# Attention started two key sub-tiles later, and weight tiles loaded ahead of bias and cache traffic, in a hybrid decoder step

### What does this kernel compute?

```python
proj = _rms(x, g_pre) @ w_in
qa, ka, va, za, qm, km, vm, om, zm, ig, fg = jnp.split(proj, SPLIT_POINTS, axis=-1)
att, wk, wv = attend(qa, ka, va, sinks)        # window 128, ALiBi, learned sinks
a_out = att * jax.nn.silu(za)
i_pre = ig + b_gate[:M_HEADS]
logf = jax.nn.log_sigmoid(fg + b_gate[M_HEADS:])
h, C, n, m = _mlstm(qm, km * (M_HEAD_DIM ** -0.5), vm, i_pre, logf, C0, n0, m0)
m_out = jax.nn.sigmoid(om) * _rms(h, g_mh) * jax.nn.silu(zm)
y = jnp.concatenate([a_out, m_out], axis=-1) @ w_out
return x + _rms(y, g_post), (wk, wv, C, n, m)
```

### What was edited?

`S_P2` moves from `S_KM + 1` to `S_KM + 3`: attention begins beside sub-tile 18 and has 21 sub-tiles before `S_P3` in place of 23. TensorE transposes the gate columns right behind sub-tile 15 and projects sub-tiles 16 and 17 before the first scores; before, it transposed them ahead of sub-tile 15 and began the scores behind it. The first gate row moves to other memory, so that sub-tile 15 can be evacuated once the rows are done; the waits for the stores of rows move to sub-tile 18. On SyncE the loads of weight tiles 4, 5, 6 and 7 move forward, and the copies of the window caches move behind tile 7.

```diff
--- before.py
+++ after.py
@@ -59,7 +59,7 @@
 NJ = len(TILES)
 NSUB = 3 * NJ
 S_KM, S_P3, S_P4 = 3 * FIRST["km"], 3 * FIRST["za"], 3 * FIRST["om"]
-S_P2 = S_KM + 1
+S_P2 = S_KM + 3
 F_TILES = 2
 S_F = 3 * F_TILES
 
@@ -179,7 +179,7 @@
     tok_lo = sb("tok_lo", [T_S, 2, TOK_H], F32, GI + 23040)
     gates = sb("gates", [P, NTILE, 2 * PQ], F32, GI + 16384)
 
-    row = [sb(f"row{n}", [MH, T], F32, Dr + n * 4 * T) for n in range(6)]
+    row = [sb(f"row{n}", [MH, T], F32, Dr + n * 4 * T if n else Fr + 8 * T) for n in range(6)]
     ib, fb, ra, rb, rc, rd = row
     NR = 3 * PQ + MH
     rows = sb("rows", [NR, T], F32, Dr + 6 * 4 * T)
@@ -376,6 +376,7 @@
         wait(sp, "w0_lo", KT)
         load_w(2)
         load_w(3)
+        load_w(4)
         wait(sp, "tok_done", NTILE)
         sp.dma_start(resets[:], i["resets"]).then_inc(s("resets_ld"), 16)
         wait(sp, "rows_ps", 1)
@@ -388,6 +389,7 @@
         sp.dma_start(bias_0[:], i["bias_first"]).then_inc(s("bias_ld"), 16)
         sp.dma_start(bias_p[:], i["bias_prompt"]).then_inc(s("bias_ld"), 16)
         sp.dma_start(bias_s[:], i["bias_sample"]).then_inc(s("bias_ld"), 16)
+        load_w(5)
         sp.wait_ge(s("vrow_st"), 16)
         sp.wait_ge(s("v_out"), 32)
         for a in range(4):
@@ -395,15 +397,15 @@
             sp.dma_start(va_w[PQ * a:PQ * (a + 1), 0, r0:NBAND, :],
                          v_rows[0:PQ * (a + 1), :].rearrange("(r p) d -> p r d", p=PQ)).then_inc(s("vw_ld0"), 16)
         sp.dma_start(va_w[:, 1, :, :], v_band(1)).then_inc(s("vw_ld1"), 16)
-        for name, cache in (("win_k_sample", "cache_win_k"), ("win_v_sample", "cache_win_v")):
-            sp.dma_start(o[name][0, :, 0:WIN - DEC_T].rearrange("b w k d -> b (w k d)"),
-                         i[cache][0, :, DEC_T:WIN].rearrange("b w k d -> b (w k d)")).then_inc(s("out"), 16)
-        load_w(4)
-        load_w(5)
+        load_w(6)
         wait(sp, "rows_done", 1)
         sp.dma_start(o["m_last_T"], m_last[:]).then_inc(s("m_out"), 16)
         sp.dma_start(r_rows, re_).then_inc(s("rrow_st"), 16)
         sp.dma_start(gl_rows, r_gl[:, T_P:T]).then_inc(s("rrow_st"), 16)
+        load_w(7)
+        for name, cache in (("win_k_sample", "cache_win_k"), ("win_v_sample", "cache_win_v")):
+            sp.dma_start(o[name][0, :, 0:WIN - DEC_T].rearrange("b w k d -> b (w k d)"),
+                         i[cache][0, :, DEC_T:WIN].rearrange("b w k d -> b (w k d)")).then_inc(s("out"), 16)
 
         def load_c(r):
             h = r // 2
@@ -421,7 +423,7 @@
                 sp.dma_start(o["C_sample"][0, bs, h].rearrange("b d v -> d b v"), Cs[:, bs, 0:MD]).then_inc(s(f"c_st{r % 2}"), 16)
 
 
-        for n in range(6, len(SEQ)):
+        for n in range(8, len(SEQ)):
             kind, j = SEQ[n]
             if (kind, j) == ("in", FIRST["qm"]):
                 wait(sp, "scored", 2)
@@ -611,14 +613,14 @@
             _, n = x_cols(c)
             last = nc.tensor.transpose(ps[0:PQ + MH, c // 4, (c % 4) * P:(c % 4) * P + n], gates[0:n, c, 0:PQ + MH], ident[0:n, 0:n])
         last.then_inc(s("rows_ps"), 1)
-        project(24 * 8)
+        project(24 * (S_KM + 1 - S_F - 1))
         wait(pe, "rows_done", 1)
         for c in range(NTILE):
             off, n = x_cols(c)
             nc.tensor.transpose(ps[0:n, c // 5, (c % 5) * NR:(c % 5 + 1) * NR], rows[:, off:off + n], ident[0:NR, 0:NR])
         mm(ps[:, 2, 0:NC * MH], ones[0:MH, 0:1].broadcast_to([MH, P]), mpd[:].rearrange("k c h -> k (c h)"), start=True, stop=True)\
             .then_inc(s("cols_ps"), 1)
-        project(24 * (S_P2 - S_KM))
+        project(24 * (S_P2 - S_KM - 1))
 
 
         def scores(u):
@@ -918,7 +920,10 @@
                 if sub == S_F:
                     wait(act, "proj_free", S_F)
                 if sub == S_KM:
+                    wait(act, "rows_done", 1)
+                if sub == S_P2:
                     act.wait_ge(s("m_out"), 16)
+                    act.wait_ge(s("rrow_st"), 32)
                     wait(act, "cols_ps", 1)
                 if sub == S_P3:
                     act.wait_ge(s("k_outd"), 32)
@@ -1234,6 +1239,7 @@
         dve.wait_ge(s("misc_ld"), 16 * 13)
         dve.wait_ge(s("resets_ld"), 16)
         wait(dve, "rows_ps", 1)
+        wait(dve, "x_scaled", NTILE)
         for dst, bias, q in ((ib, bgi, 0), (fb, bgf, PQ)):
             last = TS(dst[:], ps[q:q + MH, 0:3, :].rearrange("p b t -> p (b t)")[:, 0:T], bias[q:q + MH, 0:1], None, ALU.add)
         step(last)
```

### What did one profiled run look like?

How to read it: one execution, slowest core, us unless ns; L and a number is a source line. 1 busy time by engine, 2 the same in 40 slices (tenths; PEclk the granted TensorE clock), 3 DMA queues, 4 the chain that set the end, 5 groups by cost and what they waited for, 6 DMA issues and landing times.

```text
span 566.1 us, 10430 instructions
## 1 busy us (share of the span) xinstructions
PE 550.7 (97%) x4325; PEld 507.5 (90%) x4325; DVE 281.8 (50%) x497; ACT 210.0 (37%) x538; POOL 156.7 (28%) x146
## 2 busy tenths in 40 slices
PE   8979999999799999999999999999999999999996
PEld 8979999999788989899898989899999998888874
DVE  4984655774155656530376767425333327042223
ACT  7722322341344454542565645244322234021011
POOL 2732533402132434341113131246322220011001
PEclk9989999999899999999999999999999999999998
DMA  8820000272122212113233321321123215043321
GB/s 292 301 74 2 1 1 1 62 267 75 38 75 64 86 63 63 40 38 90 69 94 112 94 75 40 93 75 38 38 75 100 87 38 186 0 164 133 108 97 56
DMA packets 36262, 48.20 MB, mean 85 GB/s; under 512 B 4128, under 2 KB 28128, under 8 KB 36200
## 3 DMA queue, kind: packets, MB, share of 16 engines
q1 hardware_dynamic: 27224, 43.15, 24.0%
q10 hardware_dynamic: 8992, 4.40, 2.8%
HBM read 39.96 MB, written 8.56 MB: 86 GB/s over the span
## 4 chain that ended last, share of the span: by engine, by line
PE 85%; DVE 6%; DMA 3%; issue 2%; ACT 2%; SPq 1%; POOL 1%; DVEq 0%; POOLq 0%; ACTq 0%
PE ps L590 45%; PE ps L496 8%; PE ps L497 8%; PE ps L498 8%; DVE x_hl L1145 2%; PE ps L638 2%; PE ps L664 2%; DMA w_raw<-in_w_in_tiles 2%; PE ps L738 2%; PE ps L750 1%; PE ps L714 1%; PE ps L740 1%; DMA xT_raw<-in_x_T 1%; DVE wt_lo L1159 1%; PE ps L774 1%
## 5 line engine op out<-in xcount | busy, mean ns | idle before, releaser
L590 PE MATMUL ps<-x_hl,w_hi 128*128 128x368 f32 (+1 forms) x1104 | 277.4, 332 | 0.7 <-POOL w_lo L343 0.7
L590 PEld LDWEIGHTS ps<-x_hl,w_hi 128*128 128x128 f32 x1104 | 193.9, 188 | 7.5 <-issue 5.9
L590 PE MATMUL ps<-x_hl,w_lo 128*128 128x368 f32 (+1 forms) x552 | 181.7, 329 | 0.0
L590 PEld LDWEIGHTS ps<-x_hl,w_lo 128*128 128x128 f32 x552 | 104.0, 188 | 0.1
L993 ACT ACTIVATE prob<-prob,nmx 128x160 f32<-128x160 f32 x64 | 26.6, 417 | 47.0 <-DVE sd L1298 47.0
L343 POOL TENSOR_TENSOR w_lo<-w_raw,w_hi 128x1024 fp32r<-128x1024 f32 x12 | 29.5, 2462 | 49.5 <-ACT w_hi L903 49.4
L1643 POOL TENSOR_TENSOR qmT<-qmT,sg 128x368 f32<-128x368 f32 (+1 forms) x24 | 25.0, 1042 | 57.8 <-DVE sg L1488 36.4
L496 PE MATMUL ps<-wt_hi,x_hl 128*128 128x324 f32 x128 | 40.5, 316 | 0.0
L498 PE MATMUL ps<-wt_hi,x_hl 128*128 128x324 f32 x128 | 40.4, 316 | 0.0
L497 PE MATMUL ps<-wt_lo,x_hl 128*128 128x324 f32 x128 | 40.3, 315 | 0.0
L1593 POOL TENSOR_TENSOR prob<-prob,rden 128x640 f32<-128x640 f32 x16 | 20.1, 1254 | 60.2 <-DVE rden L1304 60.2
(11 more groups left out here) (244 smaller groups left out, 953.3 us busy)
## 6 DMA issues: line engine op xcount, KB each, us to landing
w_raw<-in_w_in_tiles SPq DMA_DIRECT2D x23, 512.0 KB, 3.8
w_raw<-in_w_out_tiles SPq DMA_DIRECT2D x8, 512.0 KB, 3.6
x_res<-in_x_prompt SPq DMA_DIRECT2D x8, 512.0 KB, 4.2
xT_raw<-in_x_T SPq DMA_DIRECT2D x7, 544.0 KB, 8.0
out_y_prompt<-y_out SPq DMA_DIRECT2D x7, 512.0 KB, 2.9
wt_raw<-in_w_tok SPq DMA_DIRECT2D x4, 648.0 KB, 12.1
Cs<-in_state_C SPq DMA_DIRECT2D x16, 128.0 KB, 2.3
Gt<-r_rows ACTq DMA_DIRECT2D x8, 256.0 KB, 3.5
```

The source lines that it names most:

```text
L590: last = mm(ps[:, 6 + sub % 2, 0:w], wt, xt, start=(at_ == 0), stop=(at_ == 23))
```

### What were the times without the change?

| | |
|---|---|
| time, median of 3 | 569.39 us (569.07 to 569.61) |
| profiled execution, its own time | 567.94 us |
| span of its profile | 566.1 us |
| TensorE matmul busy | 550.7 us, 97% |
| VectorE busy | 281.8 us, 50% |
| ScalarE busy | 210.0 us, 37% |
| GpSimd busy | 156.7 us, 28% |
| mean granted TensorE clock | 0.991 |
| TensorE share of the chain that ended last | 85% |

### Faster or slower?

The kernel needs nearly the same time, 0.34% less.

The changed kernel takes 566.74 us (median of 20 runs, 564.31 to 572.15) against 569.38 us (567.91 to 570.76) for the kernel before. The ratio is 0.9966, with a 95% interval of 0.995 to 0.9982: it is faster by 2.6 us, where 5.4 were forecast, and the time lies just above the stated range.

What follows compares the result with a forecast made beforehand. The prediction took TensorE to bound the kernel where the change acts, with only its own gaps counting. Removing 3.17 + 0.67 + 1.67 = 5.5 us from 569.4 gave 564.0 us, range 562.9 to 566.5.

Steps and rivals of the forecast that it cites:

- The stops and their sum of 5.5 us: TensorE's two gaps, at 128.5 and 146.6 us, and the slow clock after the second go: 3.17 + 0.67 + 1.67 us.
- a stop of 3.17 us before the first scores: At 146.6 us TensorE waits for ScalarE's exponentials of the gate columns; two sub-tiles in between would cover it: 3.17 us.
- a wait of 0.67 us for a weight tile: At 128.5 us TensorE waits for the low half of weight tile 4; loading it much earlier removes 0.67 us.
- 1.67 us of half clock behind the stop: At 151 to 153 us the granted clock was 0.50; first scores and next 24 products lose 0.54 + 1.13 us.
- That TensorE alone bounds attention: From 150 to 259 us TensorE is busy throughout, so only its own gaps count.
- The margin at the next stage: Attention ends 8.2 us nearer the next stage; its weight load lands about 275 us, ScalarE needs it at 276.81: 1 to 2 us.
- The other side: At the next stage loads land late, ScalarE stalls, TensorE stops 7 us, half clock again: 571 us; slower given 0.05.

### Why was the prediction wrong in two terms?

The main cause first. The change removed 5.5 us of stops on TensorE, as forecast, and gave 2.7 us of it back in two places that the prediction had at nothing: 1.42 us because the first load of weight rows of the next stage (`Gt`, 256 KB) came to share the DMA engines with state and weight loads, and 1.25 us because one more split (GpSimd's making of the low half of a weight tile, about 2.4 us) fell beside attention and held up VectorE, which had no room there. That leaves 2.8 us; the medians show 2.6 (569.38 to 566.74 us).

**The stops and their sum of 5.5 us: right.** The prediction summed a stop of 3.17 us before the first scores, a wait of 0.67 us for a weight tile and 1.67 us of half clock behind the stop. All three are gone in the changed kernel's trace: the first scores take 0.70 us instead of 1.24, the next 24 products 4.21 instead of 5.33. With every split beside attention started behind VectorE's scores, the stretch from the gate transposes to the first state scores took 159.20 us, 5.68 less than before the change. That the stop had a price is also seen without moving attention: with only ScalarE's exponentials made ahead of the first key evacuation, the kernel before took 566.37 us against 569.55 beside it. The stop and the half clock behind it were gone there as well, and that stretch was 3.79 us shorter; a wait of 0.6 us for VectorE and 0.33 us more for a weight tile took the rest.

**That TensorE alone bounds attention: the first step that failed.** The prediction took TensorE's being busy throughout as room on the other engines. It left out the chain of VectorE and ScalarE. One of the 17 attention units took that chain 5.3 us where no split lay between (the maxima of neighbouring units start 5.27 to 5.29 us apart), and splits come at every third sub-tile: three units with one split took it 16.8 us in the kernel before. TensorE took 55.5 us for ten units there, so 16.6 us for three. So VectorE had no room even before: the last transposed probabilities were ready at 246.87 us and TensorE's first weight load for the values began at 246.93. Moved by two sub-tiles, attention met six splits in place of five, the last of them beside the sample's maximum. There a maximum of 4 elements took 1.28 us instead of 0.16, and TensorE waited 0.82 us for the transposed probabilities, with 0.43 us more elsewhere in attention. With that one split started behind the maximum, the maximum took 0.17 us, the wait was 0.22 us and the stretch 0.54 us shorter. With all of them started behind the scores, still with 21 sub-tiles for attention, all these waits were gone. So the splits make the waits; the shorter room alone does not.

The traces tell which operations are hit. The maximum of two operands in SBUF ended with the split (164.23 and 164.22 us), while a reduction with one input that ran under the same split kept its 0.82 us. A copy, also with one input, was hit in the kernel with attention moved by one sub-tile less: it took 2.37 us instead of 0.18. For the maximum, the Trainium skill says the same in "SBUF — State Buffer", section "Who interferes with whom": a VectorE `tensor_tensor` with both inputs in SBUF contends with GpSimd's reads, and the second to issue is blocked until the first has finished. By that rule the two would end together, and the trace agrees to 0.01 us.

**The margin at the next stage: the right place, the wrong load.** This is the second step that failed. The prediction saw that loads would be pushed against the next stage, and gave the weight tile that ScalarE takes there 1 to 2 us of margin. That tile was in time: it landed at 272.22 us, and ScalarE took it at 274.34 us, directly behind an evacuation. The prediction didn't ask what else is in flight. The 256 KB `Gt` load, issued by ScalarE at 268.79 us, 0.34 us behind one weight load and 0.17 us ahead of another, landed after 7.1 us instead of at most 3.5 before the change, and TensorE waited 1.69 us instead of 0.29. With the second of those weight loads held back until `Gt` had landed, `Gt` took 5.0 us, the wait was 0.29 us again and the kernel took 565.37 us. With attention moved by one sub-tile less, the load was clear as well (3.4 us), and the kernel took 565.00 us.

The Trainium skill has the rule in "DMA: Bandwidth & Descriptors", section "Queues, rings and completion order": each DMA engine takes turns between the queue rows that have work. So a load on ScalarE's queue is not kept apart from SyncE's, and this case's 7.1 us agree with that.

**The other side (a stop there, and the half clock again): it was real, its size was not.** Forecast were 7 us of stop and 571 us. The stop was 1.4 to 1.7 us. In the changed kernel's trace no clock drop follows it. With one split started behind the sample's maximum, or every split behind its unit's scores, the stop was 1.42 and 1.58 us and the clock did fall: the granted clock was 0.50 to 0.65 from 280 to 284 us, and the rest of the kernel took 1.1 to 1.3 us longer (281.04 and 280.93 us against 279.79). With the splits made one unit later the stop was 1.38 us, and no drop followed. The two kernels without this stop (`Gt` clear of other loads) took 565.15 to 566.43 us in 5 runs and 563.45 to 566.65 us in 6; the changed kernel took 564.31 to 572.15 us in 20. The spread goes with the clock: over the whole run it was 0.996 in the shortest run of the changed kernel and 0.986 in its two longest. Where in those runs it fell is not shown, since only one execution of each kernel has a profile.

**The range: too narrow.** Its upper end, 566.5 us, left 2.5 us above the 564.0 forecast, and the two costs came to 2.67 us, though the text itself named the place of the first.

What stays open: 0.18 us between the sample update and the last matmul, seen in every kernel that moves attention (more where the clock fell); and the kernel that has both cures, every split behind its scores and the tile load behind `Gt`, which wasn't run.

### What carries over to other kernels?

Price a stop on the bounding engine with the slow matmuls behind it: here a gap of 3.17 us cost 4.84 us. An engine that is busy throughout need not be the only bound: follow the chain of the engines that feed it, and see how early they are done. When work is moved as a block, list what it newly meets at its end as well as what it leaves at its start: every load in flight on any queue, and every GpSimd operation beside a VectorE one with two inputs in SBUF, or a copy. Try first to reorder the one operation that makes the wait: five moved lines on ScalarE gave 3.2 us here, and the whole move 2.6.

### What was not expected of the hardware?

- A VectorE operation on 4 elements (two inputs in SBUF) took 0.75 to 1.51 us beside a GpSimd split of 2.4 us, and 0.16 us alone. A copy of 128x64 took 2.37 us in the same way, and 0.18 alone.
- A 256 KB load took 3.2 to 3.5 us in the kernel before, 5.0 with five loads (four of 128 KB, one of 512 KB) issued within 2.3 us before it, and 7.1 with one of 512 KB more issued 0.17 us behind it.
- The clock fell to half behind a TensorE wait of 1.42 us in one execution and stayed at full behind one of 1.69 us in another.
